# Longer lags between the steps of a gather pipeline: gate products, diagonals, requests and sums

**Trace summary.** How to read it: one execution, slowest core, us unless ns; L and a number is a source line. 1 busy time by engine, 2 the same in 40 slices (tenths; PEclk the granted TensorE clock), 3 DMA queues, 4 the chain that set the end, 5 groups by cost and what they waited for, 6 DMA issues and landing times.

```text
span 4170.8 us, 46476 instructions
## 1 busy us (share of the span) xinstructions
PE 3530.8 (85%) x17225; PEld 2266.3 (54%) x17225; DVE 2157.9 (52%) x4791; ACT 972.8 (23%) x2214; POOL 1364.4 (33%) x1537
## 2 busy tenths in 40 slices
PE   7788999999999999999899999887688866675445
PEld 3445545555555587788787787664555422121111
DVE  3566054633222487112532367776665557766664
ACT  3665023200000222101611211145223112111111
POOL 0000001172242100000000056655356666666665
PEclk9899999999999999999997999998889878666667
DMA  5335912443432334643212299998579999998998
GB/s 189 121 122 185 309 41 63 171 149 135 147 137 108 134 122 178 217 159 126 101 61 101 101 350 412 412 359 283 178 281 372 369 372 370 366 367 337 366 357 307
DMA packets 340347, 942.23 MB, mean 226 GB/s; under 512 B 25800, under 2 KB 104084, under 8 KB 327988
## 3 DMA queue, kind: packets, MB, share of 16 engines
q0 software_dynamic: 150832, 565.17, 36.0%
q1 hardware_dynamic: 188896, 373.81, 24.9%
q10 hardware_dynamic: 420, 0.62, 0.0%
HBM read 911.21 MB, written 102.76 MB: 243 GB/s over the span
## 4 chain that ended last, share of the span: by engine, by line
PE 60%; DVE 15%; issue 8%; ACT 6%; another core or an unknown queue 5%; POOL 4%; DMA 3%; SPq 0%; DVEq 0%; ACTq 0%; POOLq 0%
PE bank L875 21%; PE bank L2994 9%; PE bank L3211 4%; DVE ring L2559 3%; PE bank L2735 3%; PE bank L2963 3%; POOL ring L1369 2%; POOL arena L1384 2%; PE bank L2798 1%; PE bank L2926 1%; PE bank L2950 1%; PE bank L3076 1%; DVE arena L2443 1%; PE bank L2640 1%
## 5 line engine op out<-in xcount | busy, mean ns | idle before, releaser
L3211 PE MATMUL bank<-arena 64*64 64x512 f32 x2720 | 481.3, 710 | 233.4 <-issue 128.2
L1369 POOL DMA_INDIRECT ring<-in_peer_u,arena x512 | 539.9, 1055 | 344.1 <-DVE ring L2559 170.1
L1384 POOL DMA_INDIRECT arena<-in_peer_v,arena x424 | 441.3, 1041 | 315.8 <-PE bank L3211 136.3
L875 PE MATMUL bank<-hT,ring 128*128 128x256 f32 (+1 forms) x1536 | 445.2, 452 | 2.5 <-ACT hT L776 1.7
L875 PE MATMUL bank<-arena,ring 128*128 128x256 f32 (+1 forms) x1536 | 442.1, 450 | 0.0
L3211 PEld LDWEIGHTS bank<-arena 64*64 64x64 f32 x2720 | 134.1, 154 | 515.1 <-issue 428.2
L2994 PE MATMUL bank<-hT,ring 128*128 128x256 f32 x1536 | 369.6, 398 | 30.3 <-DVE hT L2273 17.2
L2559 DVE SCALAR_TENSOR_TENSOR ring<-ring,bank 128x1024 f32<-128x1024 f32 x256 | 307.5, 1217 | 136.7 <-DMA ring<-in_peer_u,arena 100.3
L875 PEld LDWEIGHTS bank<-hT,ring 128*128 128x128 f32 x1536 | 292.1, 191 | 154.3 <-issue 120.6
L875 PEld LDWEIGHTS bank<-arena,ring 128*128 128x128 f32 x1536 | 291.8, 190 | 148.9 <-issue 121.7
L2994 PEld LDWEIGHTS bank<-hT,ring 128*128 128x128 f32 x1536 | 301.7, 200 | 100.0 <-issue 50.0
(11 more groups left out here) (564 smaller groups left out, 5512.4 us busy)
## 6 DMA issues: line engine op xcount, KB each, us to landing
ring<-in_mlp_w SPq DMA_DIRECT2D x32, 2048.0 KB, 9.1
ring<-in_ada_w SPq DMA_DIRECT2D x24, 2048.0 KB, 9.4
late_weights<-in_mlp_w SPq DMA_DIRECT2D x32, 1024.0 KB, 12.6
ring<-late_weights SPq DMA_DIRECT2D x32, 1024.0 KB
ring<-weights_kept SPq DMA_DIRECT2D x32, 1024.0 KB
s_store<-arena POOLq DMA_DIRECT2D x8, 2816.0 KB, 9.7
ring<-in_w_in SPq DMA_DIRECT2D x10, 2048.0 KB, 7.9
arena<-s_store SPq DMA_DIRECT2D x16, 1024.0 KB, 6.1
```

The costliest lines, as they stand in the source:

```text
L875: last = pe.matmul(bank[:, 0:hi - lo], w[:, k, m * P:(m + 1) * P], x[:, k, lo:hi], start=(k == 0), stop=(k == 7))
L1369: pool.indirect_dma_start(u_row[k % ERING], None, I["peer_u_2"][0], bass.IndirectOffsetOnAxis(idxs[:, k // EXPERTS, k % EXPERTS:k % EXPERT ...
L1384: pool.indirect_dma_start(v_row[v_slot(v)], None, I["peer_v_2"][0], bass.IndirectOffsetOnAxis(idxs[:, v // EXPERTS, v % EXPERTS:v % EXPERT ...
L3211: last = pe.matmul(banks[2 * r + n][QUADS[r if y == 0 else 1 - r], :], diag[QUADS[r], (v + y) % V_SLOTS, :], v_row[v_slot(v + y)][QUADS[r] ...
```

**Starting point.**

| | before |
|---|---|
| time, median of 3 runs | 4058.99 us (4056.66 to 4059.54) |
| span of the profiled execution | 4170.8 us |
| busy share of PE, DVE, ACT, POOL | 85%, 52%, 23%, 33% |
| q0 software_dynamic, the queue of the gathers | 565.17 MB, 36.0% of 16 engines' span |
| chain that ended last, by engine | PE 60%, DVE 15%, issue 8%, ACT 6% |

**Task.**

```python
def peer_ffn(h, wq, subkeys, u_tab, v_tab):
    q = (t @ wq).reshape(ntok, PEER_HEADS, 2, PEER_DH)
    sc = jnp.einsum('thpd,hpkd->thpk', q, subkeys)
    s1, i1 = lax.top_k(sc[:, :, 0], PEER_TOPK)
    s2, i2 = lax.top_k(sc[:, :, 1], PEER_TOPK)
    ...
    gate = jax.nn.softmax(best, axis=-1)
    def block(args):                       # 128 tokens
        tb, ib, gb = args
        act = jax.nn.gelu(jnp.einsum('phkd,pd->phk', u_tab[ib], tb)) * gb
        return jnp.einsum('phk,phkd->pd', act, v_tab[ib])
```

**Patch.** The lags of the gate products, diagonals, v requests and sums go from 9, 10, 12, 12 to 13, 20, 26, 26, that of the tile's end from 14 to 28, that of VectorE's own additions from 13 to 27. The factors are kept for 32 rows instead of 16. In the first tile VectorE adds rows up to 64 instead of 80. ScalarE evicts the late queries three ticks after TensorE's tick for them instead of in the same tick.

```diff
-V_LAG, ACT_LAG, DIAG_LAG, SUM_LAG, TILE_LAG = 12, 9, 10, 12, 14
-ACT_GROUPS = 4
-ADD_ROWS, ADD_LAG, ADD_FLUSH, ADD_FROM = 80, 13, 95, 2 * EXPERTS
+V_LAG, ACT_LAG, DIAG_LAG, SUM_LAG, TILE_LAG = 26, 13, 20, 26, 28
+ACT_GROUPS, ACT_KEPT = 4, 32
+ADD_ROWS, ADD_LAG, ADD_FLUSH, ADD_FROM = 64, 27, 95, 2 * EXPERTS
...
-SIDE_FROM, SIDE_TO, LATE_FROM, LATE_STEP = 4, 214, 226, 6
+SIDE_FROM, SIDE_TO, LATE_FROM, LATE_STEP, LATE_KEPT = 4, 214, 226, 6, 3
...
-        acts = rstd[:, 160:160 + AGROUP * ACT_GROUPS]
+        acts = rstd[:, 160:160 + ACT_KEPT]
...
-                    act.activation(diag[:, d % V_SLOTS, :], eye2, ACT.Copy, scale=acts[:, d % (AGROUP * ACT_GROUPS):d % (AGROUP * ACT_GROUPS) + 1]).then_inc(S("diag_ready"), 1)
+                    act.activation(diag[:, d % V_SLOTS, :], eye2, ACT.Copy, scale=acts[:, d % ACT_KEPT:d % ACT_KEPT + 1]).then_inc(S("diag_ready"), 1)
...
                 for step, n in SIDE.get(k, ()):
-                    side(step, 1, n)
+                    if (step, n) not in LATE_TAIL:
+                        side(step, 1, n)
+                for step, n in SIDE.get(k - LATE_KEPT, ()):
+                    if (step, n) in LATE_TAIL:
+                        side(step, 1, n)
...
-                    a = g % (AGROUP * ACT_GROUPS)
-                    if added(g - AGROUP * ACT_GROUPS + AGROUP - 1):
-                        dve.wait_ge(S("v_added"), rows_added(g - AGROUP * ACT_GROUPS + AGROUP))
+                    a = g % ACT_KEPT
+                    if added(g - ACT_KEPT + AGROUP - 1):
+                        dve.wait_ge(S("v_added"), rows_added(g - ACT_KEPT + AGROUP))
```

More of the change, by code:

```diff
@@ L2562, in _ @@
                 if added(v):
-                    row, factor = v_row[v_slot(v)], acts[:, v % (AGROUP * ACT_GROUPS):v % (AGROUP * ACT_GROUPS) + 1]
+                    row, factor = v_row[v_slot(v)], acts[:, v % ACT_KEPT:v % ACT_KEPT + 1]
                     dve.wait_ge(S(f"v_landed{v_slot(v) // 2}"), v_landings(v))
```

**Predicted.** In the last stage it took a fully busy PE, DMA share 1.02, as the first part's limit and the gathers behind row 214. Its terms, -22 - 7 - 17 + 20 = -26 us, gave 4033 us, between 3992 and 4076.

**After the run.** The kernel needs nearly the same time, 0.21% more.

| | before | after |
|---|---|---|
| time, median of 20 runs each | 4058.73 us (4049.96 to 4065.38) | 4067.49 us (4058.44 to 4074.93) |
| ratio after / before | | 1.0021, 95% interval 1.0015 to 1.0027 |
| span of the profiled execution | 4170.8 us | 4072.5 us |

The spans can't be set against each other: the profiled execution of before lost 112 us to its timed runs, that of after 5 us. It is the one that after is compared with.

The account below looks back on a forecast made before the run.

Parts of the forecast that it names:

- The 14 rows put off: Behind row 214: 14 second-table rows pass there from the first part, 1.42 us each at 369 GB/s, adding 20 us.
- The 22 us of waits for diagonals: First part of the last stage: PE waited 21.7 us for diagonals; nearly all of it taken as saved.
- its two terms on waits: 22 us saved from PE's diagonal waits in the first part, 17 us from diagonal and score waits in the second.
- The 7 us of TensorE's time for 6 rows: First part: 6 rows leave PE, 8 matmul instructions of 136 ns each, 1.09 us per row, saving about 7 us.
- The 17 us in the tail: Second part: PE waited 32.2 us for diagonals, DVE 44.2 us for late-copied scores; 17 us of this counted as gained.
- The side that the forecast named as the strongest against it: Diagonal waits turn into waits for late rows; 14 rows cost 20 us against 4 us back: 4075 us; slower had chance 0.23.

**Why the prediction was wrong: the rows put off cost their 20 us, and the waits taken away gave little back.**

The forecast was 4033 us for 4059; 4067.5 us was measured. Its sum had four terms. They are judged below on one profile of the changed kernel and a second one of the kernel before, which has 4060.1 us; their times lie 2 and 7 us over the medians, so a few microseconds between two profiles say little. "The dot of row n" is VectorE's step with that row of the first table; the row of the second table is requested and summed a lag later. The gathers run beside the "side" work of earlier layers up to row 214 and set the pace behind it.

**The 14 rows put off: right.** The forecast counted 20 us for 14 rows of the second table that pass behind row 214. When the dot of row 208 begins, the kernel before has requested 202 rows of the second table and the changed kernel 188, and from there to the end it takes 830.9 us before and 850.5 us after. With half of the extra lag it is 196 rows and 839.5 us. A row is 0.524 MB, 1.28 us at the 408 GB/s at which the gathers run there until the drain, so the bytes make 18 of the 19.6 us; the forecast's 1.42 us a row came from a slower execution, so that its 20 us fit so well is in part luck. Most of it shows at the end as a longer drain: from the dot of row 511 to the end 32.0 us before, 49.9 us after. This is the main cause of the slower time. Windows of before (second profile) and after, from the dot of row 208 on and at the drain: length, then busy time of PE, PEld, DVE, ACT and POOL, the granted clock of TensorE, the busy share of the DMA engines and GB/s.

```profile
3229.00:4060.00 831.00, 451.60 (x2512) 163.20 (x2504) 602.04 (x1369) 144.14 (x432) 602.72 (x608) 0.74 1.00 397
...
4030.00:4040.00 10.00, 7.07 (x48) 1.99 (x48) 2.53 (x5) 1.57 (x7) 3.50 (x3) 0.74 0.88 352
4040.00:4045.00 5.00, 2.92 (x16) 1.03 (x18) 2.14 (x2) 0.00 (x0) 0.00 (x0) 0.69 0.05 21
```

```profile
3222.00:4072.00 850.00, 472.17 (x2620) 172.09 (x2616) 600.75 (x1370) 145.55 (x446) 614.15 (x622) 0.75 1.00 397
...
4040.00:4050.00 10.00, 7.00 (x50) 1.74 (x44) 2.57 (x2) 0.85 (x4) 4.01 (x5) 0.83 0.96 382
4050.00:4055.00 5.00, 2.15 (x24) 0.65 (x20) 2.57 (x2) 0.00 (x0) 0.00 (x0) 1.00 0.09 35
```

The reader is to see the same 397 GB/s over 831 and over 850 us: the stretch got longer because it has more to move, not because anything in it got slower. The DMA engines fall silent some 20 us before the end in both.

**The 22 us of waits for diagonals: wrong.** The forecast took a wait of TensorE that is named in the trace for time that comes back when the wait goes. Nearly all of these waits lie in the 16 rows from 96 to 112, where the convolutions of the side work run as a chain of VectorE and ScalarE steps. These 16 rows take 87.3 us before and 86.2 us after: 1.1 us was gained. Groups by line in this stretch, before (second profile, 2749 to 2836 us), then after (2739 to 2825 us):

```profile
L3211 PE MATMUL bank<-arena 64*64 64x512 f32 x144 | 21.5, 695 | 17.5 <-ACT arena L1851 17.5
...
L2989 PE MATMUL bank<-blk,ident 128*128 128x3 f32 x20 | 3.7, 257 | 0.0
...
L1702 ACT ACTIVATE ring<-ring 128x256 f32<-128x256 f32 x8 | 3.3, 417 | 34.1 <-DVE ring L2239 34.1
```

```profile
L3215 PE MATMUL bank<-arena 64*64 64x512 f32 x164 | 20.9, 601 | 0.0
...
L2993 PE MATMUL bank<-blk,ident 128*128 128x3 f32 x20 | 4.1, 275 | 10.1 <-DVE ring L2243 10.1
...
L1702 ACT ACTIVATE ring<-ring 128x256 f32<-128x256 f32 x8 | 3.3, 417 | 34.1 <-DVE ring L2243 34.1
```

The 17.5 us in front of the sums vanish, and 10.1 us appear in front of the side work's products (L2989, L2993 after), which need a PSUM bank that VectorE's convolution (L2239, L2243 after) has to empty first. The rest of the time is filled by more and longer matmul records (TensorE is busy for 69.5 us before, 75.9 after), while ScalarE waits 34.1 us for the convolutions in both. The old slack between products, diagonals and sums was put back at the new distance. Then the waits for diagonals returned to 18.5 us; the 16 rows took 88.0 us for 86.2, the first 208 rows 816.1 for 812.5, and by the medians the loss to the kernel before grew by 6.5 us. So the whole slack is worth a few microseconds, not the 39 that the forecast took for it in its two terms on waits.

**The 7 us of TensorE's time for 6 rows: right in sign, wrong in cause.** Up to row 96 the changed kernel is 12.6 us ahead (341.8 to 329.2 us). TensorE is busy nearly throughout there, but the DMA share is 1.00 too, and the time follows the requests: with VectorE's additions up to row 64 in all three, it is 342.6 us at the old lags with 88 rows of the second table requested, 338.0 at half of the extra lag with 81, and 329.2 in the changed kernel with 74. Taking 8 of the changed kernel's sums off TensorE again, at the same 74 requests, gave 331.3 us, no gain at all. The old slack at the new distance, with 73 requested, gave 327.9. So the forecast charged the 14 transfers to the second part and put what they free in the first at nothing. Behind the convolutions, from row 112 to 208, the changed kernel loses 3.8 us again (393.2 to 397.1 us); the kernel before with additions to 64 alone has 396.8 there, so it isn't shown that the lags do this. In all the first 208 rows give back 9.9 us, where the forecast counted 29. Windows up to row 96 and from row 112 to 208, before (second profile), then after:

```profile
2407.00:2749.00 342.00, 327.98 (x1672) 257.98 (x1670) 249.67 (x564) 51.34 (x135) 205.42 (x187) 0.98 1.00 398
...
2836.00:3229.00 393.00, 325.42 (x1988) 216.10 (x1986) 251.66 (x637) 141.06 (x323) 204.32 (x189) 0.90 0.81 297
```

```profile
2409.00:2739.00 330.00, 321.23 (x1614) 257.73 (x1616) 240.37 (x555) 47.37 (x130) 194.02 (x172) 0.98 0.99 388
...
2825.00:3222.00 397.00, 327.03 (x1980) 217.70 (x1972) 251.71 (x638) 140.51 (x323) 208.99 (x192) 0.89 0.80 296
```

The stretch with room, at a DMA share of 0.81 and 0.80, gains nothing from the change: both kernels request 114 rows of the second table between the dots of rows 96 and 208. The Trainium skill, Perfetto Trace Analysis, section Optimization Strategy, suggests interleaving stretches whose most contended engines differ; the trace agrees from the other side, as this change takes transfers out ahead of row 96 and puts them behind row 214, where the DMA share is 1.02 to 1.03, and leaves the stretch between as it was.

**The 17 us in the tail: wrong.** They came from rows of one profiled execution that was 112 us longer than the timed runs, with 343 to 369 GB/s behind row 214. Profiled again, the same kernel runs there at 406 to 410 GB/s and a DMA share of 1.02 to 1.03, without a single wait for diagonals; from the dot of row 208 to that of row 511 it takes 798.9 us, the changed kernel 800.6. The late evictions, which lie in this stretch, were not tried alone. The table of the profile told of the disturbed execution ahead of time: a span of 4170.8 beside a time of 4059.

Together: -9.9 us up to row 208 and +19.6 behind it make +9.8 by the profiles (1653.2 to 1663.0 us from the first dot to the end), 8.8 us by the timed runs.

**The side that the forecast named as the strongest against it**, 4075 us, said that the waits for diagonals only hide others, so that the 14 rows cost their 20 us against 4 us given back. It had the cost right and the exchange of waits wrong: they became waits for VectorE's convolutions, not for rows that land late. What came back was 9.9 us, not 4.

**The 8 rows moved from VectorE to TensorE** were first held to be the cause, as the kernel before with additions to row 64 alone took 8.3 us longer. That was not it: with all lags as changed and 40 rows added again the kernel took 4068.7 us, within the noise the same as without. At the old lags the sums of rows 64 to 80 fall in ticks 77 to 93 (a tick is one turn of the engines' common loop, with the dot of one row), where TensorE is busy nearly throughout; at the new ones in ticks 91 to 107, mostly in the convolutions' stretch, where it stands idle for 17.5 of 87 us before. That this is why the 8 rows cost 8 us at one place and nothing at the other is argued from the ticks, not shown, and the traces bear it out in part only: with the 8 rows moved at the old lags the dot of row 96 comes 0.8 us later, that of row 112 3.8 us and that of row 208 7.3 us. Additions up to row 80 with the long lags were not tried, since side work takes the running sum's place in memory before the last of them would be due.

**What to carry to other kernels.**

A longer lag between a request and its use is paid in transfers that leave the start of the pipeline and enter its end. Where the DMA engines bound the end, count the bytes still to come at the moment that stretch begins: here its length followed them to within 3 us. A wait that the trace names is worth what the next wait behind it leaves, so look at the time of the stretch and at who else is late in it before crediting the wait. And compare the profiled execution with the timed runs first: where they differ by more than the effect looked for, its waits may be those of that execution alone.

**What the runs showed of the hardware.**

One profiled execution moved the gathers behind row 214 at 343 to 369 GB/s and a DMA share of 0.91 to 0.97, where the same kernel in another execution reached 406 to 410 GB/s at 1.02 to 1.03. So the share a little under 1 did not mean that the DMA engines had room that a better order of steps would have filled; what slowed that execution is not shown. The Trainium skill, DMA: Bandwidth & Descriptors, section Where 436 GB/s comes from, puts the ceiling of the 16 SBUF ports that the DMA engines share at 435 GB/s; these runs stay below it, at 412 GB/s at the most in a window of 100 us.
